# Hybrid decoder step on one core: outputs gated behind the next unit's mask, one product for the scores of first tiles, sample products in pairs, spatial products after the attention products

## Chip, cores and metric

One core of a Trainium2 chip runs the whole step as one launch. The metric is the device time in microseconds, a median over runs. One further execution was recorded by the hardware profiler; all rows below are from it.

## What is computed (reference, cut)

```python
def hybrid_layer(x, attend, ...):        # x: 512 prompt rows, and 8 x 4 sample rows, of 1024
    z = rms_norm(x, g_pre) @ w_in        # 1024 -> 3072 columns: q 512, k 256, v 256, ga 512, u 512, vs 512, gg 512
    att = attend(q, k, v)                # 8 heads of 64 on 4 kv heads, causal; samples: top 3 of 4 past blocks of 256
    u = gelu(u); v = group_layer_norm(gelu(vs), g_sgu)
    mixed = einsum('gts,bcsgd->bctgd', tril(w_sp), chunks_of_128(v)) + b_sp
    mix = concatenate([att * silu(ga), u * mixed * silu(gg)])
    y = x + rms_norm(mix @ w_out, g_post)
```

For the 512 prompt rows the block selection keeps all past blocks, so the prompt's attention is plain causal attention over up to four key blocks of 128. The new rows of k, v and of the normalised v are outputs too.

## The kernel before, in words

The kernel is written by hand, engine by engine. One list of steps (`schedule`, with the helper `after(h, steps)`) is walked by all engines; each engine issues its own part of every step in this order, and semaphores join them. So an engine is a strict queue: a step that waits holds everything behind it on that engine.

**Z halves.** The input projection has 24 column tiles of 128. Each is computed in two halves of the tokens (256 and 288 columns), h = 0 to 47. Float values are split into a high part in a rounded format and a low part, so every product takes three matmuls (high by high, low by high, high by low): 24 matmuls for a Z half. From h = 30 on, every Z half is followed by a slice of the prompt's attention.

**Units.** There are 16 units u = (kv head, query tile i of 128), each with two heads g and i + 1 key blocks; u modulo 4 is i. Unit u goes through the halves like this:

- h = 30 + u: `PSC` u, the scores on TensorE into PSUM tile S (k high, then k low; at least 256 columns wide), the mask with the row's extreme on VectorE (L1312), the exponential on ScalarE (L976). `PN` u: reciprocal of the sum on VectorE (L1318, L1319). `PS` u: normalisation on ScalarE (L985).
- h = 31 + u: `PTR` u, transposes of the probabilities on TensorE (L1438) into the banks T, their high part by ScalarE (L995), the low part by VectorE (L1325), which frees the bank.
- h = 32 + u: `PPV` u, products with v (L1662). `ATT` u: ScalarE copies half of the output to SBUF (L1003), VectorE adds the halves (L1334, twice) and multiplies by the gate (L1339). The first units share one PSUM bank O for this, from unit 5 on there are two.

In every half VectorE also takes the gate of the Z half just done (`ZE`, L1156).

**Banks T.** All transposes and spatial products use T[n % 2] with n counted in schedule order (`T_OF`). `bank_free(engine, n)` waits until use n - 2 has been read; the reader of each use stands in `T_FREED_BY`. A PTR takes two uses (one per head), SP and DOT one.

**Other steps in the region.** `SP` gp (L1672): spatial products of one pair of channel groups for all four chunks, read by VectorE (L1346, L1350). `SPS`: the same for the samples. `LNM`: a VectorE multiplication of 128x512 in the layer norm of v (L1302), then one on GpSimd. `DOT` 1: transposes of the samples' attention output, copied by VectorE (L1278). `AS`: the samples' gate.

**Output stage.** `MIX` k half: high and low part of the mixed activations (ScalarE, VectorE). `Y` c, c = 0 to 3: first 512 output columns, 24 matmuls each (L1476 to L1478) for k = 2c, 2c + 1 and four token tiles. `YS` p: the samples' product, unsplit 32-bit (L1696), on w_out as loaded. `Y2` tt: last 512 columns. Pieces of w_out are split by ScalarE and VectorE in the steps named by `OUT_SPLITS`; the DMA for pieces 4, 5 waits for YS 0, that for 6, 7 for YS 1. `YF` and `YH` fold the samples' parts and take squares.

The order of one half before:

```python
        if spread and spread != [0]:
            after(h, ("SP", spread[0]))
        if spread == [0]:
            after(h, ("PSC", u), ("SP", 0), ("PN", u), ("PPV", u - 2), ("PTR", u - 1))
```

SP 0, 1, 2 belong to h = 43, 45, 47.

Of the kernel before, what the change touches and what calls it, by code (L numbers as in the profile page):

```python
# [35 lines left out]
f32r = mybir.dt.float32r  # L36
bf16 = mybir.dt.bfloat16
i32 = mybir.dt.int32
ALU = mybir.AluOpType
# [3 lines left out]
P = 128  # L43
D = 1024
KD = D // P
SEQ, DEC_B, DEC_T = 512, 8, 4
# [5 lines left out]
HEADS, KVH, HD = 8, 4, 64  # L52
# [5 lines left out]
NEG = -1.0e30  # L58
# [18 lines left out]
WARM = (4, 1, 1, 3)  # L77
UNITS = [(kvh, i) for kvh in range(KVH) for i in range(4)]
HALF_ORDER = [(0, 0), (1, 0), (2, 0), (0, 1), (1, 1), (2, 1)] + [(n, half) for n in range(3, NT) for half in range(2)]
HALF_AT = {nh: h for h, nh in enumerate(HALF_ORDER)}  # L80


def schedule():

    s = [("XT", tt) for tt in range(TT)]
    side = {}

    def after(n, *steps):
        side.setdefault(n, []).extend(steps)


    for m, h in enumerate((3, 4, 5, 6, 10, 11, 12, 13, 15, 16, 17, 18, 21, 22, 23, 24)):
        after(h, ("KTR", m))
    after(6, ("WT",))
    after(8, ("WB",))
    after(9, ("DSC", 0), ("DSC", 1))
    after(12, ("KOW",))
    after(14, ("DSC", 2), ("DSC", 3), ("DOWN",))
    after(15, ("OWN",), ("DSM", 0))
    after(17, ("DEX", 0))  # L100
    after(16, ("KVN", 4), ("KVN", 0))
    for n, h in enumerate((17, 20, 22)):
        after(h, ("KVN", 1 + n))
    for j in range(2):
        after(22 + j, ("KTB", j))
        after(34 + j, ("KTD", j))
    after(19, ("DPT", 0))
    after(20, ("DSC", 4), ("DSC", 5), ("DPV", 0, 0), ("DPV", 0, 1))
    after(22, ("DPV", 0, 2), ("DPV", 0, 3))
    after(24, ("DPV", 0, 4), ("DPV", 0, 5))  # L110
    after(27, ("DEX", 1))
    for n, h in enumerate((24, 25, 27, 28)):
        after(h, ("VSN", n))
    after(25, ("DSC", 6), ("DSC", 7), ("DPV", 0, 6), ("DPV", 0, 7))
    after(26, ("DOD", 0), ("DSM", 1))
    after(28, ("DOT", 0))
    after(30, ("DPT", 1))
    for pg in range(8):
        after(31 + pg // 2, ("DPV", 1, pg))
    after(29, ("VSN", 4))  # L120
    for n, tt in enumerate((4, 0, 1, 2, 3)):
        after(33 + 2 * n, ("LNM", tt))
    after(35, ("DOD", 1))
    after(36, ("DOT", 1))
    after(40, ("AS",))
    first = 30
    for h in range(first, 2 * NT):
        u = h - first
        spread = [gp for gp in range(3) if h == 2 * TILE_OF["gg", gp] + 3]
        if spread and spread != [0]:  # L130
            after(h, ("SP", spread[0]))
        if spread == [0]:
            after(h, ("PSC", u), ("SP", 0), ("PN", u), ("PPV", u - 2), ("PTR", u - 1))
        else:
            if u < 2:
                after(h, ("GTA", u), ("PSC", u), ("GTH", u), ("PN", u))
            elif u < len(UNITS):
                after(h, ("PSC", u), ("PN", u))
            if 1 <= u < len(UNITS) + 1:
                after(h, ("PTR", u - 1))  # L140
            if 2 <= u < len(UNITS) + 2:
                after(h, ("PPV", u - 2))
        after(h, ("ZE", h // 2, h % 2))
        if u < len(UNITS):
            after(h, ("PS", u))
        if 2 <= u < len(UNITS) + 2:
            after(h, ("ATT", u - 2))
        if u == 2:
            after(h, ("LN",))
    after(2 * NT - 2, ("MIX", 0, 0), ("MIX", 1, 0))  # L150
    for h, (n, half) in enumerate(HALF_ORDER):
        s.append(("Z", n, half))
        if h < first:
            s.append(("ZE", n, half))
        s += side.get(h, [])
    s += [("MIX", 0, 1), ("MIX", 1, 1), ("MIX", 2, 0), ("MIX", 2, 1), ("MIX", 3, 0), ("MIX", 3, 1)]
    s += [("SP", 3), ("SPS",), ("YS", 0), ("Y", 0), ("MIX", 4, 0), ("MIX", 4, 1), ("MIX", 5, 0), ("MIX", 5, 1),
          ("YS", 1), ("Y", 1), ("MIX", 6, 0), ("MIX", 6, 1), ("MIX", 7, 0), ("MIX", 7, 1),
          ("YF", 0), ("Y", 2), ("YS", 2), ("Y", 3), ("YS", 3), ("YH",), ("YF", 1)]
    s += [("Y2", tt) for tt in Y_ORDER]  # L160
    return s

# [30 lines left out]

OUT_SPLITS = {("Y", 0): [1], ("Y", 1): [2, 4], ("Y", 2): [3, 5], ("Y", 3): [6], ("YS", 3): [7]}
SPLIT_ORDER = list(range(NT + 1)) + [NT + c for s_ in OUT_SPLITS.values() for c in s_]
GATE_HALVES = [2 * n + half for n, o in enumerate(ORDER) if o[0] in ("ga", "gg") for half in range(2)]

# [58 lines left out]
def build(nc, x_prompt, x_sample, cache_k, cache_v, page_table, g_pre, w_in, g_sgu, w_spatial,  # L258
# [13 lines left out]
    with ExitStack() as ctx:  # L272
# [11 lines left out]
        def place(name, shape, dt, at):  # L284
            return nc.alloc_sbuf_tensor_at(name, shape, dt, offset=at)
# [23 lines left out]
        R_Q = region(32768)  # L309
        x_sb = place("x_sb", [P, TT, D], fp32, R_Q)  # L310
        xn = place("xn", [P, 3, D], fp32, R_Q + 20480)
        q_st = place("q_st", [P, HEADS, SEQ], f32r, R_Q)
        k_hi = place("k_hi", [P, KVH, SEQ], f32r, R_Q + 16384)
        k_lo = place("k_lo", [P, KVH, SEQ], f32r, R_Q + 24576)
        x_res = place("x_res", [P, TT, D], fp32, R_Q)
        y_part = place("y_part", [SMP, 3, 512], fp32, R_Q + 20480)
        y_sum = place("y_sum", [SMP, 2, 512], fp32, R_Q + 26624)
# [26 lines left out]
        probs = place("probs", [P, 2, 2, SEQ], fp32, R_D)  # L344
# [16 lines left out]
        causal = small("causal", [P, SEQ], bf16)  # L361
# [34 lines left out]
        nmax = small("nmax", [P, 2, 2])  # L396
# [12 lines left out]
        def psum(name, cols):  # L409
# [4 lines left out]
        S = psum("S", 1024)  # L414
# [3 lines left out]
        Y = [[Z[0][:, :], S[:, 0:512], S[:, 512:1024], Z[1][:, :], O[0][:, :]],  # L418
             [T[1][:, :], O[1][:, :], Z[0][:, :], None, T[0][:, :]]]
# [58 lines left out]
        psc = sem("psc")  # L478
        p_masked = sem("p_masked")
# [579 lines left out]
        def _(dve):  # L1059
# [32 lines left out]
            for s in SCHEDULE:  # L1092
                kind = s[0]
                if kind == "XT":
                    tt = s[1]
# [13 lines left out]
                elif kind == "Z":  # L1109
                    if next_split(*s[1:]) is not None and lo_by(next_split(*s[1:])) == "dve":  # L1110
                        split_lo(next_split(*s[1:]))
                    if s[1] == TILE_OF["u", 3]:
                        half, h = s[2], HALF_AT[s[1], s[2]]
# [4 lines left out]
                elif kind == "ZE":  # L1118
                    n, half = s[1], s[2]
                    h = HALF_AT[n, half]  # L1120
# [26 lines left out]
                    elif what in ("ga", "gg"):  # L1147
                        g = GATE_HALVES.index(h)
# [26 lines left out]
                elif kind == "WB":  # L1175
                    n = T_OF[s]
# [9 lines left out]
                elif kind == "KVN":  # L1186
                    tt = s[1]
# [115 lines left out]
                elif kind == "PSC":  # L1303
# [5 lines left out]
                        dve.wait_ge(t_full, T_OF["PTR", u - 2] + 2)  # L1309
                    for g in range(2):  # L1310
                        dve.wait_ge(psc, 2 * u + g + 1)
                        nc.vector.tensor_tensor_reduce(probs[:, u % 2, g, 0:keys], S[:, g * 512:g * 512 + keys], causal[:, SEQ - keys:SEQ],  # L1312
                                                       -1.0, -4 * NEG, ALU.add, ALU.min, accum_out=nmax[:, u % 2, g:g + 1]).then_inc(p_masked, 1)
                elif kind == "PN":
# [5 lines left out]
                elif kind == "PTR":  # L1320
                    u, n = s[1], T_OF[s]
                    blocks = UNITS[u][1] + 1
                    for g in range(2):
# [2 lines left out]
                                                T[(n + g) % 2][:, 0:blocks * P].rearrange("p (j q) -> p j q", q=P),  # L1326
                                                pT_hi[:, u % 2, 0:blocks, g, :].bitcast(fp32), ALU.subtract)\
                            .then_inc(t_free["dve"], 1)
                elif kind == "ATT":
                    u = s[1]  # L1330
                    kvh, i = UNITS[u]
                    dve.wait_ge(o_hi, u + 1)
# [100 lines left out]
        def _(pe):  # L1433
# [47 lines left out]
            for s in SCHEDULE:  # L1481
# [142 lines left out]
                elif kind == "PSC":  # L1624
# [7 lines left out]
                    for g in range(2):  # L1632
                        if u:
                            pe.wait_ge(p_masked, 2 * u - 1 + g)
                        out = S[:, g * 512:g * 512 + keys]
                        q = q_st[:, 2 * kvh + g, i * P:(i + 1) * P]
                        mm(out, q, k_hi[:, kvh, 0:keys], start=True, stop=False)  # L1637
                        mm(out, q, k_lo[:, kvh, 0:keys], start=False, stop=True).then_inc(psc, 1)  # L1638
                elif kind == "PTR":
# [118 lines left out]
```

## Time and profile before

| | |
|---|---|
| median of 3 runs | 276.41 us (276.36 to 278.03) |
| profiled execution | 276.48 us, span 274.8 us |
| TensorE busy, share of the span | 267.4 us, 97% |
| VectorE | 190.8 us, 69% |
| ScalarE | 167.2 us, 61% |
| GpSimd | 85.1 us, 31% |
| chain that ended last | TensorE 82%, ScalarE 10%, VectorE 5% |

The span runs from the first to the last instruction of the record; 1.7 us lie around it. The matmul busy time counts matmuls that overlap in the array, so what a matmul costs is read from the distance between starts. Lines carry the start in us from the span's start, then the duration.

### The profile page before, as it was taken

The numbers are of one execution on the slowest core, as the hardware profiler recorded it, in microseconds if no ns is written. First come the engines' busy times: TensorE is split into PE (matmuls) and PEld (weight loads), VectorE is DVE, ScalarE is ACT, GpSimd is POOL, SyncE is SP. The second block draws the span as 40 slices with busy tenths as digits, with TensorE's granted clock in tenths as the row PEclk, the third lists the DMA queues.
The fourth block names the chain that finished last, engine by engine and source line by source line (L and its number), as shares of the span: only waits on it lengthen the run. The fifth ranks groups of instructions, "written<-read, shape, count | busy, mean of one in ns | idle before, by whom it ended". The sixth has DMA issues, their size and how long they took to land.

```text
span 274.8 us, 6135 instructions
## 1 busy us (share of the span) xinstructions
PE 267.4 (97%) x2127; PEld 235.8 (86%) x2127; DVE 190.8 (69%) x491; ACT 167.2 (61%) x387; POOL 85.1 (31%) x100
## 2 busy tenths in 40 slices
PE   7999999999999999999999999999999999999992
PEld 2799998998997888999788999998999976668892
DVE  4795896599835446857667877877967894818772
ACT  5974569531693323196989677787776644537621
POOL 4576604310302032324143973534251410000000
PEclk9999999999999999999999999999999999999998
DMA  7999997469898978604482318013028204040053
GB/s 242 320 254 219 215 249 144 144 180 276 232 313 232 312 233 280 220 0 156 140 247 85 67 19 263 1 35 120 0 67 327 89 1 153 10 145 0 21 191 115
DMA packets 31026, 43.39 MB, mean 158 GB/s; under 512 B 3043, under 2 KB 23523, under 8 KB 30996
## 3 DMA queue, kind: packets, MB, share of 16 engines
q1 hardware_dynamic: 27266, 29.76, 38.1%
q0 software_dynamic: 3728, 13.24, 16.0%
q8 instruction: 17, 0.28, 0.5%
q14 instruction: 13, 0.11, 0.1%
q10 hardware_dynamic: 2, 0.00, 0.0%
HBM read 39.59 MB, written 3.41 MB: 156 GB/s over the span
## 4 chain that ended last, share of the span: by engine, by line
PE 82%; ACT 10%; DVE 5%; issue 2%; DVEq 0%; POOL 0%; ACTq 0%; POOLq 0%
PE Z L1521 13%; PE Z L1522 12%; PE Z L1526 12%; PE T L1438 4%; PE O L1598 3%; PE S L1563 3%; PE O L1662 2%; ACT probs L976 2%; PE Z L1476 2%; PE S L1478 2%; PE S L1477 2%; PE S L1476 2%; PE Z L1478 2%; PE Z L1477 2%; PE S L1637 2%
## 5 line engine op out<-in xcount | busy, mean ns | idle before, releaser
L1521 PE MATMUL Z<-act_hi,w_hi 128*128 128x288 f32 (+1 forms) x344 | 89.7, 293 | 0.4 <-ACT zvs L900 0.3
L1522 PE MATMUL Z<-act_lo,w_hi 128*128 128x288 f32 (+1 forms) x344 | 88.1, 288 | 0.0
L1521 PEld LDWEIGHTS Z<-act_hi,w_hi 128*128 128x128 f32 x344 | 64.7, 188 | 2.7 <-issue 1.7
L1522 PEld LDWEIGHTS Z<-act_lo,w_hi 128*128 128x128 f32 x344 | 64.8, 188 | 0.0
L711 POOL TENSOR_TENSOR w_lo<-w_raw,w_hi 128x1024 fp32r<-128x1024 f32 x16 | 38.3, 2396 | 55.3 <-ACT w_hi L823 55.3
L1526 PE MATMUL Z<-act_hi,w_lo 128*128 128x256 f32 (+1 forms) x336 | 48.9, 288 | 0.0
L1526 PEld LDWEIGHTS Z<-act_hi,w_lo 128*128 128x128 f32 x336 | 44.9, 188 | 0.0
L823 ACT ACTIVATE w_hi<-w_raw 128x1024 fp32r<-128x1024 f32 x32 | 33.6, 1052 | 15.0 <-DMA w_raw<-in_w_out 10.0
L1070 DVE TENSOR_TENSOR w_lo<-w_raw,w_hi 128x1024 fp32r<-128x1024 f32 x15 | 18.3, 1224 | 16.2 <-ACT w_hi L823 16.2
L976 ACT ACTIVATE probs<-probs,nmax 128x128 f32<-128x128 f32 (+3 forms) x32 | 17.7, 555 | 12.6 <-DVE nmax L1312 12.5
L1197 DVE STREAM_TRANSPOSE kT<-k_ring 128x1024 f32<-128x1024 f32 x16 | 19.8, 1235 | 0.5 <-PE S L1563 0.2
L719 POOL DMA_DIRECT2D w_raw<-in_w_in x10 | 9.3, 927 | 33.0 <-DVE w_lo L1070 29.3
L985 ACT ACTIVATE probs<-probs,rsum 128x128 f32<-128x128 f32 (+3 forms) x32 | 16.2, 556 | 0.2
L1312 DVE CUSTOM_DVE_ANT_0 probs<-S,causal 128x128 f32<-128x128 f32 (+3 forms) x32 | 14.3, 484 | 2.6 <-PE S L1638 2.6
L1325 DVE TENSOR_TENSOR pT_lo<-T,pT_hi 128x128 fp32r<-128x128 f32 (+3 forms) x32 | 14.2, 484 | 1.4 <-ACT pT_hi L995 0.9
L1334 DVE TENSOR_TENSOR O<-O,o_tmp 64x128 f32<-64x128 f32 x32 | 9.5, 296 | 6.9 <-ACT o_tmp L1003 6.2
L1438 PE MATMUL T<-ident,probs 128*128 128x128 f32 x80 | 12.1, 276 | 0.5 <-ACT probs L985 0.3
L995 ACT ACTIVATE pT_hi<-T 128x128 fp32r<-128x128 f32 (+3 forms) x32 | 11.9, 422 | 0.4 <-PE T L1438 0.4
L804 POOL TENSOR_TENSOR zu<-zu,zgg 128x544 f32<-128x544 f32 x4 | 5.4, 1354 | 20.3 <-DVE zgg L1156 20.3
L1662 PE MATMUL O<-pT_hi,v_st 128*128 128x256 f32 x40 | 11.6, 317 | 0.0
L900 ACT ACTIVATE zvs<-Z 128x256 f32<-128x256 f32 (+1 forms) x8 | 3.1, 396 | 13.8 <-PE Z L1526 13.8
L1438 PEld LDWEIGHTS T<-ident,probs 128*128 128x128 f32 x80 | 9.2, 140 | 2.3 <-ACT probs L985 1.3
(279 smaller groups left out, 556.1 us busy)
## 6 DMA issues: line engine op xcount, KB each, us to landing
w_raw<-in_w_in POOLq DMA_DIRECT2D x10, 1024.0 KB, 7.8
k_ring<-in_cache_k SPq DMA_DIRECT2D x64, 128.0 KB, 4.8
v_ring<-in_cache_v SPq DMA_DIRECT2D x64, 128.0 KB, 3.2
w_raw<-in_w_out SPq DMA_DIRECT2D x8, 512.0 KB, 4.4
x_sb<-in_x_prompt SPq DMA_DIRECT2D x4, 512.0 KB, 4.7
w_raw<-in_w_in SPq DMA_DIRECT2D x4, 512.0 KB, 7.2
x_res<-in_x_prompt SPq DMA_DIRECT2D x4, 512.0 KB, 5.3
out<-y_sb SPq DMA_DIRECT2D x8, 256.0 KB, 2.1
```

The source lines that it names most:

```text
L711: nc.gpsimd.tensor_tensor(w_split_tile(False, n), w_tile(n), w_split_tile(True, n).bitcast(fp32), ALU.subtract)\
L823: nc.scalar.activation(w_split_tile(True, n), w_tile(n), ACT.Copy).then_inc(w_hi_done, 1)
L976: ins = nc.scalar.activation(part, part, ACT.Exp, scale=-1.0, bias=nmax[:, u % 2, g:g + 1], accum_out=psums[:, u % 2, g:g + 1])
L985: nc.scalar.activation(part, part, ACT.Copy, scale=rsum[:, u % 2, g:g + 1]).then_inc(p_norm[g], 1)
L1070: nc.vector.tensor_tensor(w_split_tile(False, n), w_tile(n), w_split_tile(True, n).bitcast(fp32), ALU.subtract)\
L1197: nc.vector.transpose(kT[:, m // 2 % 2, m % 2, :, :, :].rearrange("p q a j -> p (q a j)"), k_slot(m).rearrange("p q c -> p (q c)")).then_i ...
L1312: nc.vector.tensor_tensor_reduce(probs[:, u % 2, g, 0:keys], S[:, g * 512:g * 512 + keys], causal[:, SEQ - keys:SEQ], -1.0, -4 * NEG, ALU. ...
L1438: return nc.tensor.transpose(T[n % 2][0:out_rows, col:col + rows], in_, ident[0:rows, 0:rows])
L1521: mm(out, wh[:, k, :], act_hi[:, k, cols], start=(k == 0), stop=False)
L1522: mm(out, wh[:, k, :], act_lo[:, k, cols], start=False, stop=False)
L1526: last = mm(out, wl[:, k, :], act_hi[:, k, cols], start=False, stop=(k == KD - 1))
L1662: last = mm(O[o_bank(u)][:, 0:256], v_st[:, j, kvh, :], part[:, u % 2, j, :, :].rearrange("p g q -> p (g q)"), start=(j == 0 and e == 0), ...
```

## The change

- `PSC` for i = 0: k high and k low of the first key block lie side by side (`k_both`), so one product per head gives both partial scores in 256 columns; VectorE adds them (with the causal mask on one) before the masked minimum.
- `ATT` is divided: ScalarE's copy stays, VectorE's sum and gate become `ATD`. For units 4 to 14 ATD u - 3 stands between the mask and the reciprocals of unit u; units 0 to 3 and 15 keep it behind ATT.
- `SP` 0, 1, 2 stand behind PTR, PPV and ZE of their half. LNM moves from the start of halves 33 to 41 to their end, DOT 1 and AS to the end of theirs.
- YS 0 and YS 1 stand together behind Y 0, YS 2 and YS 3 behind Y 3; the splits of w_out are dealt out anew.

```diff
+ATT_LATE = 4
-    for n, tt in enumerate((4, 0, 1, 2, 3)):
-        after(33 + 2 * n, ("LNM", tt))
     after(35, ("DOD", 1))
-    after(36, ("DOT", 1))
-    after(40, ("AS",))
     first = 30
     for h in range(first, 2 * NT):
         u = h - first
         spread = [gp for gp in range(3) if h == 2 * TILE_OF["gg", gp] + 3]
-        if spread and spread != [0]:
+        if u < 2:
+            after(h, ("GTA", u), ("PSC", u), ("GTH", u), ("PN", u))
+        elif u < len(UNITS):
+            after(h, ("PSC", u), *([("ATD", u - 3)] if u - 3 >= ATT_LATE else []), ("PN", u))
+        else:
+            after(h, ("ATD", u - 3))
+        if 1 <= u < len(UNITS) + 1:
+            after(h, ("PTR", u - 1))
+        if 2 <= u < len(UNITS) + 2:
+            after(h, ("PPV", u - 2))
+        after(h, ("ZE", h // 2, h % 2))
+        if spread:
             after(h, ("SP", spread[0]))
-        if spread == [0]:
-            after(h, ("PSC", u), ("SP", 0), ("PN", u), ("PPV", u - 2), ("PTR", u - 1))
-        else:
-            if u < 2:
-                after(h, ("GTA", u), ("PSC", u), ("GTH", u), ("PN", u))
-            elif u < len(UNITS):
-                after(h, ("PSC", u), ("PN", u))
-            if 1 <= u < len(UNITS) + 1:
-                after(h, ("PTR", u - 1))
-            if 2 <= u < len(UNITS) + 2:
-                after(h, ("PPV", u - 2))
-        after(h, ("ZE", h // 2, h % 2))
         if u < len(UNITS):
             after(h, ("PS", u))
         if 2 <= u < len(UNITS) + 2:
             after(h, ("ATT", u - 2))
+            if u - 2 < ATT_LATE or u - 2 == len(UNITS) - 1:
+                after(h, ("ATD", u - 2))
         if u == 2:
             after(h, ("LN",))
+        if u in (3, 5, 7, 9, 11):
+            after(h, ("LNM", (4, 0, 1, 2, 3)[(u - 3) // 2]))
+        if u == 6:
+            after(h, ("DOT", 1))
+        if u == 10:
+            after(h, ("AS",))
...
-    s += [("SP", 3), ("SPS",), ("YS", 0), ("Y", 0), ("MIX", 4, 0), ("MIX", 4, 1), ("MIX", 5, 0), ("MIX", 5, 1),
-          ("YS", 1), ("Y", 1), ("MIX", 6, 0), ("MIX", 6, 1), ("MIX", 7, 0), ("MIX", 7, 1),
-          ("YF", 0), ("Y", 2), ("YS", 2), ("Y", 3), ("YS", 3), ("YH",), ("YF", 1)]
+    s += [("SP", 3), ("SPS",), ("Y", 0), ("MIX", 4, 0), ("MIX", 4, 1), ("MIX", 5, 0), ("MIX", 5, 1),
+          ("YS", 0), ("YS", 1), ("Y", 1), ("MIX", 6, 0), ("MIX", 6, 1), ("MIX", 7, 0), ("MIX", 7, 1),
+          ("YF", 0), ("Y", 2), ("Y", 3), ("YS", 2), ("YS", 3), ("YH",), ("YF", 1)]
...
-OUT_SPLITS = {("Y", 0): [1], ("Y", 1): [2, 4], ("Y", 2): [3, 5], ("Y", 3): [6], ("YS", 3): [7]}
+OUT_SPLITS = {("Y", 0): [1], ("Y", 1): [2], ("Y", 2): [3, 4], ("Y", 3): [5, 6], ("YS", 2): [7]}
...
+                        if keys == P:
+                            part = probs[:, u % 2, g, 0:P]
+                            link(nc.vector.tensor_tensor(part, S[:, g * 512:g * 512 + P], causal[:, SEQ - P:SEQ], ALU.add))
+                            nc.vector.tensor_tensor_reduce(part, S[:, g * 512 + P:g * 512 + 2 * P], part,
+                                                           -1.0, -4 * NEG, ALU.add, ALU.min, accum_out=nmax[:, u % 2, g:g + 1]).then_inc(p_masked, 1)
+                            continue
...
+                        if i == 0:
+                            mm(out, q, k_both[:, :, kvh, 0:P], start=True, stop=True).then_inc(psc, 1)
+                            continue
```

## Rows read from the trace of the kernel before

**Rows 1.** Page, busy us (share of the span) and instructions; granted clock by slice
```profile
PE 267.4 (97%) x2127; PEld 235.8 (86%) x2127; DVE 190.8 (69%) x491; ACT 167.2 (61%) x387; POOL 85.1 (31%) x100
...
PEclk9999999999999999999999999999999999999998
```

**Rows 2.** Chain that ended last, about 189: start us, us, what
```profile
188.96 0.72 ACT probs L985
...
189.73 0.33 PE T L1438
```

**Rows 3.** TensorE timeline: start us, us, what [idle before <-releaser]
```profile
189.10 0.28 PE L1638 MATMUL S<-k_lo,q_st 128*128 128x256 f32 x1
189.73 1.27 PE L1438 MATMUL T<-ident,probs 128*128 128x128 f32 x8 [0.35 <-ACT probs L985]
...
150.19 1.04 PE L1438 MATMUL T<-ident,probs 128*128 128x128 f32 x8
...
169.91 1.18 PE L1438 MATMUL T<-ident,probs 128*128 128x128 f32 x8
...
211.26 1.26 PE L1438 MATMUL T<-ident,probs 128*128 128x128 f32 x8
```

**Rows 4.** Timeline of TensorE and VectorE about DOT 1, and four transposes elsewhere
```profile
160.40 0.91 PE L1438 MATMUL T<-ident,probs 128*128 128x128 f32 x4
...
180.03 0.60 PE L1438 MATMUL T<-ident,probs 128*128 128x128 f32 x4
...
159.90 0.85 DVE L1278 COPY q_s<-T 64x32 f32<-64x32 f32 x4
```

**Rows 5.** VectorE timeline in half 41 (unit 11)
```profile
184.60 0.62 DVE L1334 TENSOR_TENSOR O<-O,o_tmp 64x128 f32<-64x128 f32 x2 [0.60 <-ACT o_tmp L1003]
...
185.46 0.68 DVE L1302 TENSOR_TENSOR vn<-vn,ln_rstd 128x512 f32<-128x512 f32 x1
186.06 0.68 DVE L1312 CUSTOM_DVE_ANT_0 probs<-S,causal 128x512 f32<-128x512 f32 x1
...
188.72 1.02 DVE L1325 TENSOR_TENSOR pT_lo<-T,pT_hi 128x384 fp32r<-128x384 f32 x2
```

**Rows 6.** VectorE timeline in half 39 (unit 9)
```profile
176.53 0.42 DVE L1312 CUSTOM_DVE_ANT_0 probs<-S,causal 128x256 f32<-128x256 f32 x1
...
178.39 0.47 DVE L1325 TENSOR_TENSOR pT_lo<-T,pT_hi 128x128 fp32r<-128x128 f32 x2
```

**Rows 7.** TensorE timeline in half 43 (unit 13, SP 0)
```profile
194.75 0.28 PE L1637 MATMUL S<-k_hi,q_st 128*128 128x256 f32 x1
194.87 0.28 PE L1638 MATMUL S<-k_lo,q_st 128*128 128x256 f32 x1
...
195.32 1.09 PE L1672 MATMUL T<-wspT,vn 128*64 128x128 f32 x16
196.34 0.39 PE L1662 MATMUL O<-pT_hi,v_st 128*128 128x256 f32 x1
...
197.40 0.38 PE L1438 MATMUL T<-ident,probs 128*128 128x128 f32 x2
```

**Rows 8.** TensorE timeline in half 45 (unit 15, behind SP 1)
```profile
206.15 0.50 PE L1637 MATMUL S<-k_hi,q_st 128*128 128x512 f32 x1
...
207.19 0.82 PE L1438 MATMUL T<-ident,probs 128*128 128x128 f32 x6
207.76 0.36 PE L1662 MATMUL O<-pT_hi,v_st 128*128 128x256 f32 x1
```

**Rows 9.** TensorE timeline about YS 1
```profile
226.62 0.40 PE L1478 MATMUL Z<-w_lo,act_hi 128*128 128x512 f32 x1
226.94 1.07 PE L1696 MATMUL O<-w_raw,zgg 128*32 128x512 f32 x8
227.94 0.50 PE L1476 MATMUL Z<-w_hi,act_hi 128*128 128x512 f32 x1
228.28 0.40 PE L1477 MATMUL Z<-w_hi,act_lo 128*128 128x512 f32 x1
```

More of the change, by code:

```diff
@@ L312, in build @@
         q_st = place("q_st", [P, HEADS, SEQ], f32r, R_Q)
-        k_hi = place("k_hi", [P, KVH, SEQ], f32r, R_Q + 16384)
-        k_lo = place("k_lo", [P, KVH, SEQ], f32r, R_Q + 24576)
+        k_both = place("k_both", [P, 2, KVH, SEQ], f32r, R_Q + 16384)
+        k_hi, k_lo = k_both[:, 0, :, :], k_both[:, 1, :, :]
         x_res = place("x_res", [P, TT, D], fp32, R_Q)
@@ L1328, in _ @@
                             .then_inc(t_free["dve"], 1)
-                elif kind == "ATT":
+                elif kind == "ATD":
                     u = s[1]
```

## Prediction

> **What bounds the kernel now.** I read the page first: its engine table and its slices. TensorE is busy for 97% of the span at full clock, VectorE for 69% [rows 1]. So nearly all of the 274.8 us are TensorE's own work, and an edit is worth only what it does to that work or to the few gaps in it. Next I read the chain that ended last. Through most of the span it runs on TensorE, but between 160 and 190 us it alternates between ScalarE and VectorE: there the softmax of a unit is as long as TensorE's work beside it, and at its end a normalisation on ScalarE releases TensorE's transposes [rows 2]. TensorE's timeline shows the gaps. The last score product of unit 12 is issued at 189.10, the transposes of unit 11 at 189.73: 0.63 us where the pitch of such products is 0.12, so 0.5 us lost. Eight transposes without a wait take 1.04 us; this group takes 1.27, two others 1.18 and 1.26: 0.6 us more between them [rows 3]. A fourth gap is of another kind: four transposes at 160.40 take 0.91 us where an undisturbed four take 0.60, because their PSUM bank still holds the samples' outputs, which VectorE reads until 160.75 [rows 4].
>
> Why the softmax is late stands on VectorE's timeline: before the mask of unit 11 (186.06) it sums and gates unit 9's output, three instructions from 184.60 to 185.46, and multiplies a row of the layer norm, 0.6 us more [rows 5].
>
> **Part by part.** The sum is made against the profiled execution, 276.48 us with its 274.8 us span; the median of the runs is 276.41.
>
> *Scores of the first tiles.* Units 0, 4, 8, 12 have one key block. Before, each head takes two products of 256 columns at a pitch of 0.12 us [rows 7]; after, one. Two products less per unit: 0.24 us each, 0.94 in all. In exchange VectorE adds the halves first. The new addition is like the 128-column subtractions, two in 0.47 us [rows 6]; with the wait between them I take 0.38 us per head, 0.77 per unit, 3.1 us in all. At units 8 and 12 the moved gating leaves room, so this costs nothing (without the room, up to 0.5 us each). At unit 0 VectorE still has the gelu of the last u tile behind the mask, and at unit 4 outputs still share one PSUM bank, so that the next product with v waits for the gating: there I expect about 0.25 us of waiting each, which eats the gain. Net gain 0.5 us; bounds 0 and 0.94.
>
> *Gating behind the next mask (units 4 to 14).* It takes 0.86 us from before the mask to after it [rows 5], into a time in which VectorE waits for the exponentials anyway. The multiplications of the layer norm now stand before the short masks, not before the long ones. The mask of a long unit then starts when its scores land, up to 0.86 + 0.6 = 1.4 us sooner, so the normalised probabilities are there before TensorE asks: the gaps of [rows 3], 0.5 + 0.6 = 1.1 us, should go. What is late next: the reciprocals of the sums now stand behind the gating, some 0.5 us later against their exponentials. They are covered by ScalarE's copies of the transposed probabilities, which stand before its normalisation and are about as long as VectorE's low parts of the same blocks (0.47 us for one block, 1.02 for three [rows 5, 6]), and by 0.4 to 0.6 us of slack between the norms and the transposes of a long unit: the mask ends 1.3 us sooner than before, of which the gap of [rows 3] takes 0.5 and the reciprocals 0.2 to 0.4. If that cover fails it costs 0.5 us in each of three long units.
>
> *Samples' transpose (DOT 1) behind the unit's work.* The 0.31 us of [rows 4] go. Its four copies (0.85 us) now precede the long mask of unit 7; a long mask can start some 1.4 us sooner than it did (above), which is more than they take. The multiplication AS, one short instruction, is likewise covered.
>
> *Samples' products in pairs.* A switch between the 32-bit exact products and the rounded ones costs on both sides: the last Y product before YS takes 0.32 us to the next issue, the first after it 0.34, where 0.235 is the pitch [rows 9]: 0.19 per round trip. YS 2 and YS 3 together save one. YS 0 had followed SPS, of its own kind, so there is no saving at the first pair. The w_out load that waits for YS 0 starts some 6 us later, behind Y 0 (YS 1 stood at 226.94 [rows 9]), and its pieces are multiplied only in Y2, four Y steps later: free. SP 2 behind the last product with v, next to SP 3, saves a round trip too: 0.19. Sum 0.4 us; bounds 0.2 and 0.6. Y 0 now starts 1.0 us sooner after the last Z; the mixing it needs is then done 1 us before its third tile asks.
>
> *Spatial products last (SP 0, SP 1): the new waits.* The T banks alternate, and a use waits until the use two before it was read. Before, SP 0 and SP 1 come ahead of the unit's transposes, so their bank was freed a half tile ago. After, SP 0 stands right behind the transposes of unit 12 and the product with v of unit 11. Two uses before it is head 0 of these very transposes, which VectorE frees only after it has masked unit 13, gated unit 10, taken two reciprocals and done the low part. Everything of TensorE stands behind this wait, the next Z half first.
>
> SP 0's price: from the start of a two-block mask to the end of that low part [rows 6] shows 178.39 + 0.24 - 176.53 = 2.1 us, and the gating in between adds about 0.45: 2.55. The mask starts 0.5 us after the first score product (0.12 to the second of head 0, 0.28 until that is through, 0.1 for the signal); so the bank is free at 3.1 us. TensorE is there after the scores (0.47), two transposes (0.13) and eight products with v (1.06) [rows 7]: 1.66. **1.4 us lost.** SP 1's: unit 15 has four blocks. From its kind of mask to the first low part (three blocks) [rows 5] shows 188.72 + 0.51 - 186.06 = 3.2 us, with 0.2 for the gating 3.4 (ScalarE, with its longer exponentials, covers the rest), from 0.8 us after the first score product (0.34 + 0.40 and a signal): 4.2. TensorE arrives after scores of 4 x 0.235, transposes of 0.57 and four products with v of 0.14: 2.06 [rows 8]. **2.1 us lost.** The kind switches beside SP 0 and SP 1 stay as many, but two of them now lie in the wait, so I subtract 0.1 each: 3.3 us. Bounds: 2.2, if the gating hides entirely and the low part is early, and 4.3, if VectorE comes half a microsecond late to both masks. SP 2's bank was freed a half tile ago: no wait; SPS waits for SP 2's read, ready as TensorE comes.
>
> Sum: -0.5 - 1.1 - 0.3 - 0.4 + 3.3 = +1.0; with 0.2 for what the restarts add, +1.2. 276.4 + 1.2 = **277.6 us**.
>
> **The rivals.** (A) *The bank waits don't bind*, the rest comes as worked out: 276.4 - 2.3 = 274.1. For it speaks that VectorE's mask will start early; against it that the low part stands four steps behind the mask in VectorE's order, and the program can't overtake. Partial hiding lies between.
>
> (B) *The late reciprocals take the gating's place* (slower): ScalarE waits at its normalisation, and the transposes of units 7, 11, 15 come 0.5 us late each, while none of the gaps in [rows 3] closes (1.1 us kept). 277.6 + 1.5 + 1.1 = 280.2. It decides once the reciprocals end after ScalarE's copies of the block before by more than those 0.4 to 0.6 us. Against it: for long units the copies before the norm are of three blocks, and by the sums above head 0's reciprocal is done some 0.5 us before they end.
>
> (C) *Clock.* In the trace the granted clock stays at 1.00, the full 2.4 GHz level [rows 1], but past its first 2 us the waits view has no gap of TensorE longer than 0.4 us, so one of 2 us is not shown. If the clock fell to 1.2 GHz after SP 1's wait, one Z half of 24 products at 0.12 us would take 2.9 us more: 280.5. The Trainium skill, "TensorE: Matmul & The Clock Gate", Part 1, has the gate fall back to half rate after an idle window; no run here shows it yet.
>
> (D) *It doesn't do what it says:* everything small, waits and gains both half: 276.4 to 277.
>
> **How the numbers follow.** My forecast holds 0.62 (its own range 276.4 to 279.0: the sum's bounds, of which not all end together), A with partial hiding 0.17, B 0.12, C 0.03, D 0.06. The 80% range reaches from A's 274.1 to 279.1 and leaves out B and C and half of A's lower side. 1% is 2.8 us, about what a measurement of this kernel tells from no change. Faster than 273.65: only A with all bounds at their best, 0.05. Slower than 279.17: B, C and the forecast's tail, 0.14. Within: 0.81.
>
> **What would show it.** Right: TensorE idle by about 1.4 us before the first L-line of SP and 2.1 before the second, the releaser the low-part subtraction on VectorE; the groups of eight transposes at 1.04 us; the four at 0.60; scores of units 0, 4, 8, 12 in two products; masks of long units starting within 0.9 us of the scores. Wrong: SP 0 and SP 1 issued without idle time (A); exponentials done and ScalarE idle before L985, released by a reciprocal (B); a granted clock under 1.00 after either wait (C). A new wait in the output stage, at Y 1 or YS 1, would be one I have not seen: the margins there are 1.0 and 1.3 us.

## Result and the profile after

The changed kernel takes 281.24 us in the median (279.73 to 282.38, 6 runs), the kernel before 276.67 (6 runs): a ratio of 1.0149, 95% interval 1.0123 to 1.0175. It is slower by 1.5%, where 277.6 was forecast and 279.1 was the upper end. The profiled execution took 281.37 us with a span of 279.4.

The page, the rows that answer to [rows 1]:

```profile
PE 266.9 (96%) x2119; PEld 237.1 (85%) x2119; DVE 191.6 (69%) x499; ACT 167.9 (60%) x387; POOL 86.0 (31%) x100
...
PEclk9999999999999999999999979999999999999998
```

TensorE has eight products less and is busy for 0.5 us less, so most of the lost time lies in gaps. And one slice of the granted clock is not full: the 24th, from 161 to 168 us. The waits view of TensorE names the gaps (total us, times, longest):

```profile
PE T L1686 <- DVE pT_lo L1335: 3.2, 2, 1.9
PE T L1448 <- DVE pT_lo L1335: 2.2, 1, 2.2
```

L1686 is SP, L1448 a transpose, L1335 VectorE's low part. Two of the three waits were forecast. The chain up to SP 0 (start us, us, what; the second mask and the second addition are left out here) shows the first as it was worked out: scores, two masks, gating of unit 10, reciprocals, low part, and only then the spatial product:

```profile
197.86 0.42 DVE probs L1322
...
198.67 0.30 DVE O L1344
...
199.33 0.29 DVE zga L1349
...
200.05 0.29 DVE pT_lo L1335
...
200.39 0.32 PE T L1686
```

TensorE stood still for 1.27 us before it (1.4 forecast) and for 1.89 us before SP 1 (2.1 forecast). The third wait was not seen: DOT 1, in the timeline of TensorE and then of VectorE in half 36:

```profile
160.40 0.60 PE L1448 MATMUL T<-ident,probs 128*128 128x128 f32 x4
160.75 0.36 PE L1676 MATMUL O<-pT_hi,v_st 128*128 128x256 f32 x1
...
163.48 0.44 PE L1448 MATMUL T<-ident,od 128*128 128x128 f32 x2 [2.25 <-DVE pT_lo L1335]
```

```profile
160.20 0.68 DVE L1306 TENSOR_TENSOR vn<-vn,ln_rstd 128x512 f32<-128x512 f32 x1
160.80 0.55 DVE L1322 CUSTOM_DVE_ANT_0 probs<-S,causal 128x384 f32<-128x384 f32 x1
...
163.00 0.76 DVE L1335 TENSOR_TENSOR pT_lo<-T,pT_hi 128x256 fp32r<-128x256 f32 x2
```

The four transposes at 160.40 are back to 0.60 us, as forecast from [rows 4], but the samples' transposes, now behind them, use the bank that head 0 of these transposes fills. They wait until VectorE has masked unit 6 and taken the low part of unit 5. Behind the wait the Z half is slow. The windows view of TensorE (stretch; length; busy us and products; granted clock; DMA share; GB/s):

```profile
163.50:167.00 3.50, 3.50 (x17) 0.60 0.04 5
```

Sixteen products that took 2.11 us before now take 3.58: the granted clock had fallen from the 2.4 to the 1.2 GHz level, and came back within the half. Half by half, worked out from the starts of the first score products in the two timelines:

| stage, us | before | after | what |
|---|---|---|---|
| halves 30 to 35 | 31.90 | 31.50 | fewer score products in 30 and 34 |
| half 36 | 4.93 | 8.77 | DOT 1's wait, slow clock |
| half 37 | 4.89 | 4.88 | |
| halves 38 to 42 | 25.31 | 23.97 | gaps gone, fewer score products |
| half 43 | 5.71 | 7.05 | SP 0's wait |
| 44 to the first Y product | 20.71 | 20.97 | SP 1's wait 1.9; less: YS 0 moved away 1.0; SP 2 about 0.35, unit 15's transposes 0.2 |
| first Y product to the end | 53.6 | 54.1 | YS 0 added 1.0, so 0.5 gained |
| sum, from the first score product | 147.0 | 151.2 | |

The first score product itself came at 127.72 and 128.19. In all profiled executions below it lay between 127.6 and 130.2, depending on waits in the loading stretch before 85 us, whose steps the edits don't touch. I therefore compare the single profiles from this product on (**attention to end**; before 147.0, which some expectations below round to 147.1), and leave the whole time to the timed runs where there are several.

The gaps inside the groups of eight transposes are gone, in the units 7, 11 and 15 that [rows 3] shows:

```profile
173.58 1.04 PE L1448 MATMUL T<-ident,probs 128*128 128x128 f32 x8
...
192.52 1.04 PE L1448 MATMUL T<-ident,probs 128*128 128x128 f32 x8
...
217.00 1.04 PE L1448 MATMUL T<-ident,probs 128*128 128x128 f32 x8
```

### The profile page after: what moved, and what is told of

Same layout as the page of the kernel before. It is cut to its first block, busy times and chain, and to the rows that moved or that the text cites. A ratio compares the mean times of both kernels' runs of the same rounds, so it can differ in the third digit from the quotient of the medians.

```text
span 279.4 us, 6127 instructions
## 1 busy us (share of the span) xinstructions
PE 266.9 (96%) x2119; PEld 237.1 (85%) x2119; DVE 191.6 (69%) x499; ACT 167.9 (60%) x387; POOL 86.0 (31%) x100
## 4 chain that ended last, share of the span: by engine, by line
PE 74%; SPq 12%; DVE 4%; issue 4%; DMA 3%; ACT 2%; DVEq 0%; POOL 0%; POOLq 0%
PE Z L1531 11%; PE Z L1532 11%; PE Z L1536 10%; SPq L615 5%; PE T L1448 4%; SPq L626 4%; PE O L1676 3%; DMA v_ring<-in_cache_v 3%; SPq L605 2%; PE Z L1486 2%; PE S L1488 2%; PE S L1486 2%; PE S L1487 2%; PE Z L1488 2%; PE Z L1487 2%
## 5 line engine op out<-in xcount | busy, mean ns | idle before, releaser
L1531 PE MATMUL Z<-act_hi,w_hi 128*128 128x288 f32 (+1 forms) x344 | 91.1, 297 | 0.4 <-ACT zvs L904 0.3
L1532 PE MATMUL Z<-act_lo,w_hi 128*128 128x288 f32 (+1 forms) x344 | 89.5, 291 | 0.0
L1531 PEld LDWEIGHTS Z<-act_hi,w_hi 128*128 128x128 f32 x344 | 65.6, 191 | 3.1 <-issue 2.0
L1532 PEld LDWEIGHTS Z<-act_lo,w_hi 128*128 128x128 f32 x344 | 65.7, 191 | 0.0
L715 POOL TENSOR_TENSOR w_lo<-w_raw,w_hi 128x1024 fp32r<-128x1024 f32 x16 | 39.0, 2443 | 44.8 <-ACT w_hi L827 44.6
L1322 DVE CUSTOM_DVE_ANT_0 probs<-S,causal 128x256 f32<-128x256 f32 (+2 forms) x24 | 12.4, 554 | 12.9 <-PE S L1652 12.9
L1335 DVE TENSOR_TENSOR pT_lo<-T,pT_hi 128x128 fp32r<-128x128 f32 (+3 forms) x32 | 14.1, 484 | 1.7 <-ACT pT_hi L999 1.5
L918 ACT ACTIVATE th<-Z 128x256 f32<-128x256 f32 (+1 forms) x16 | 6.4, 397 | 12.8 <-PE Z L1536 12.7
L796 POOL TENSOR_TENSOR vn<-vn,g_sgu_bc 128x512 f32<-128x512 f32 (+1 forms) x5 | 6.4, 1283 | 20.4 <-DVE vn L1306 20.4
L1448 PE MATMUL T<-ident,probs 128*128 128x128 f32 x80 | 11.4, 273 | 0.0
```

What stands on the lines that cost most here:

```text
L715: nc.gpsimd.tensor_tensor(w_split_tile(False, n), w_tile(n), w_split_tile(True, n).bitcast(fp32), ALU.subtract)\
L1335: nc.vector.tensor_tensor(pT_lo[:, u % 2, 0:blocks, g, :], T[(n + g) % 2][:, 0:blocks * P].rearrange("p (j q) -> p j q", q=P), pT_hi[:, u ...
L1448: return nc.tensor.transpose(T[n % 2][0:out_rows, col:col + rows], in_, ident[0:rows, 0:rows])
L1531: mm(out, wh[:, k, :], act_hi[:, k, cols], start=(k == 0), stop=False)
L1532: mm(out, wh[:, k, :], act_lo[:, k, cols], start=False, stop=False)
```

## Experiments

### 1. DOT 1 back at the start of half 36

```diff
     after(35, ("DOD", 1))
+    after(36, ("DOT", 1))
...
-        if u == 6:
-            after(h, ("DOT", 1))
```

> The changed kernel with one step moved back: DOT 1 at the start of half 36, as before the change. Theory (bank rule and clock): DOT 1 behind unit 5's transposes waited 2.25 us for VectorE to free a T bank, and the granted clock then fell for one Z half (3.58 us for 16 products where 2.11 is normal). Without it half 36 goes from 8.77 back to about 4.9 us, the granted clock stays 1.00, and the time is about 3.8 us less than the changed kernel's 281.2: about 277.4, a ratio to before of 1.003. Rival (the clock falls from other causes, run by run): half 36 only gives back its 2.2 us, the clock still falls somewhere in the attention stretch, 279. Rival (the loss lies in the DMA of the value cache that ended late before 103 us): 281 or 280.7.

Measured: attention to end 148.2 us (148.18), 3.0 less than the changed kernel; half 36 takes 5.6 us (4.9 expected), the clock is full through the attention. The gain lies behind the first score product, so the value cache's load was not the cause. The median of 4 timed runs is 279.83 us (ratio 1.0094, 1.0059 to 1.0129), above the 277.4 expected. Two things bear on it. Two of the four had a mean granted clock of 0.988 and 0.989 (280.08 and 279.59 us), the one at 1.00 took 278.24; so the clock probably fell in this kernel too, whose long waits are those before SP 0 and SP 1, but these executions have no trace that shows where. And the profiled execution, 280.25, had its first score product 2.5 us late, at 130.2, with waits of 1.2 and 0.7 us in the loading stretch. Why the load was late is open. The wait that is left in half 36, in this kernel's waits view (total us, times, longest):

```profile
PE T L1447 <- DVE q_s L1281: 0.8, 1, 0.8
```

Before the change this was 0.31 us [rows 4]. The layer norm row that the change moved to the end of half 35 now stands directly before the samples' copies (start 162.19, copies 162.79 to 163.63), so the bank is read later. But it is not the whole: from the first of these four transposes to the product behind them it is 0.66 us before the change and 1.31 here; with the late gating and layer norm rows alone (run 8) it is 0.88, with the first tiles' edit alone (run 7) 1.08. The two shares, 0.22 and 0.42, make up all but 0.01 of the 0.65. The bank theory holds, and VectorE, late from two other parts of the change, comes on top of it.

### 2. Products before DOT 1's wait, twice

```diff
+                    pe.wait_ge(od_done, r + 1)
+                    if r:
+                        for _ in range(20):
+                            mm(O[1][:, 0:256], act_hi[:, 0, 0:P], act_hi[:, 1, 0:256], start=True, stop=True)
                     bank_free(pe, n)
-                    pe.wait_ge(od_done, r + 1)
```

> The changed kernel with 20 idle-filling products (256 columns, into a free output bank) on TensorE just before DOT 1 of half 36, so that TensorE works through most of the wait instead of standing still; all results stay the same. If the clock falls because TensorE stood still there, it stays at 1.00, the Z half behind has its 2.1 us for 16 products, and the time is some 1.5 us less than the changed kernel's: 279.7; the transposes still start at about 163.4. If the clock falls for another reason, it falls here too and the time is 281.2 or more.

> The version with products before DOT 1 once more, unchanged. If TensorE's standing still is what lets the clock fall, the clock is full again and half 36 takes 7.26 us. A slow clock behind the filled wait would say that the idle time isn't the cause.

Both times the clock is full behind the filled wait and half 36 takes 7.26 us, 1.51 less than 8.77. The windows of the first:

```profile
163.50:167.00 3.50, 3.50 (x26) 1.00 0.18 37
```

In the second execution the clock fell later, behind SP 1's unfilled wait of 1.89 us:

```profile
211.00:214.50 3.50, 3.36 (x26) 0.62 1.02 408
214.50:218.00 3.50, 3.50 (x29) 0.89 0.16 63
```

and the stretch from unit 15's scores to the first Y product grew from 16.39 to 17.91 us, again 1.5. So its attention to end is 151.2 like the changed kernel's, the first one's 149.7. The median of the first's 4 timed runs, 280.46, lies between what the two profiles give; its ratio is 1.015 (1.0118 to 1.0183). Filling one wait does not reliably win the 1.5 us as long as others stand.

### 3. The spatial products in front again

```diff
+        if spread and spread != [0]:
+            after(h, ("SP", spread[0]))
...
+        elif spread == [0]:
+            after(h, ("PSC", u), ("SP", 0), ("ATD", u - 3), ("PN", u))
...
+        if spread == [0]:
+            after(h, ("PPV", u - 2), ("PTR", u - 1))
```

> The changed kernel with SP 0, 1 and 2 moved back: SP 0 between scores and products with v of half 43, SP 1 and 2 at the start of halves 45 and 47. Theory: the two bank waits (1.27 and 1.89 us idle in the changed kernel) go, SP 2's saved round trip (0.19) is lost and some 0.1 of kind switches comes back: 281.2 - 2.9 = 278.3, with DOT 1's wait and the slow clock behind it unchanged. Rival (with the gating behind the mask, the scores of unit 15 come late again when SP 1 is in front): only 1.5 to 2 us less, 279.5.

Measured: no wait before SP 0 and SP 1, half 43 back at 5.71, attention to end 147.3: 3.9 less than the changed kernel. Of these 1.5 are the clock, which stayed full here although DOT 1 waited for 2.24 us as before; 2.4 are the spatial products, not the full 3.16 of the two waits. The rest comes back in front: SP 2 beside SP 3 had saved 0.35 in all, unit 15's transposes take 1.27 us again for 1.04, and 0.2 is lost before the first Y product. Median 277.18 (10 runs; 278.3 was expected, with the clock falling), ratio 1.0025 (0.9999 to 1.005). Three of the ten had a mean clock of 0.988 to 0.993 and took 278.5 to 281.6, the others 276.6 to 277.6.

### 4. Both in front

> Both moved back at once, so that what is left of the change is: one product for the scores of first tiles, the gating behind the next mask, the later layer norm multiplications, the samples' products in pairs. Theory (waits add up): 281.2 - 3.8 - 2.9 = 274.5, a ratio to before of 0.992. If the waits hid each other: 276. If the late gating or the longer first-tile masks cost TensorE something of their own, no better than before, 276.5.

The edits of 1 and 3 together. Attention to end 145.8: 5.4 less than the changed kernel, against 3.0 + 2.4 = 5.4 from the two alone with the clock counted once. The waits add up. The median is 276.31 (10 runs) and misses the 274.5 expected, which had subtracted 3.8 and 2.9 where 3.0 and 2.4 came. Its ratio is 0.9978 (0.9952 to 1.0004): a gain that the timed runs don't separate from none, and less than the 1.2 us that the profiles show from the first score product on. This kernel's profile too has a late first score product (129.9); how often that happens in the timed runs is not known.

### 5. DOT 1 at the start of half 37

```diff
     after(35, ("DOD", 1))
+    after(37, ("DOT", 1))
```

> Both steps moved back, but DOT 1 to the start of half 37 instead of 36, where TensorE has four wide score products to issue before the second head's transposes ask for the bank. Theory: the 0.78 us idle that the version with DOT 1 in half 36 shows (bank still read by the copies) goes, half 36 falls from 5.6 to about 4.7 us, half 37 grows by 0.15; from the first score product to the end 145.0 us (before 147.1, with DOT 1 in half 36 145.8). Median about 275.6, a ratio of 0.994 to before. Rival (the copies make the mask of unit 7 late): half 38 grows by 0.3 to 0.5 and the gain is only 0.3.

Attention to end 144.8 (145.0 expected), half 36 4.71, half 37 4.97, half 38 unchanged at 5.03; the waits view has no wait of TensorE left in the attention stretch. Median 274.81, ratio 0.9923 (0.9893 to 0.9954). The rival falls.

### 6. SP 1 and SP 2 behind the last product with v

```diff
+        if u == len(UNITS) + 1:
+            after(h, ("SP", 1), ("SP", 2))
```

> As the version with DOT 1 in half 37, but SP 1 and SP 2 both behind the last product with v, next to SP 3; SP 0 in front as before. Theory: no bank wait, two round trips between the kinds of products saved (0.4 us), the mask of unit 15 no longer behind SP 1's reads (0.2 us): 144.4 us from the first score product to the end. Rival (VectorE has two more reads of 1.4 us in the output stage): SPS waits 0.4 us for its bank and Y 1 for the second piece of w_out, and it is no better than the version with SP 1 and SP 2 in front, 145.0 or more.

Attention to end 144.2. The wait that the rival named is there, in this kernel's waits view:

```profile
PE T L1697 <- DVE sp_sum L1360: 0.5, 1, 0.5
```

SPS waits 0.46 us for its bank, and the version is still 0.6 us shorter. Median 274.44, ratio 0.9903 (0.9874 to 0.9933): the lowest median of this study, though the timed runs alone don't separate it from run 5. "Spatial products last" pays where the units' transposes are over, and costs where they still run.

### 7. The scores of first tiles alone

> The kernel before with one part of the change alone: one product of 256 columns per head for the scores of first tiles and the extra addition on VectorE. Two products at a pitch of 0.118 us less in halves 30, 34, 38, 42. If TensorE alone counts, each of these four stages is 0.24 us shorter. If the longer mask (0.3 us more per head) makes VectorE late, halves 34, 38 and 42, or the ones behind them, give it back: 0 to 0.1 gained each, since without the late gating the softmax is the longer chain there. I expect 0.2 in halves 30 and 34 and none in 42, 146.5 us from the first score product to the end (before 147.1).

Attention to end 147.75: 0.7 longer than before, not 0.6 shorter. Halves 30 and 34 are 0.24 us shorter as expected, but half 36 has 0.54 us idle at the samples' copies (0.12 before), half 43 is 0.39 longer, all of it at the two transposes of unit 12, again a first tile (0.54 us to the next product, where it was 0.14), and the waits view has this for half 42:

```profile
PE T L1444 <- ACT probs L985: 1.0, 1, 1.0
```

1.02 us before the transposes of unit 11, where it was 0.35. The mask of unit 11 starts 2.63 us after its first score product, 2.19 before the edit: VectorE is further behind. That the extra additions of unit 8, two of 0.3 us, brought it there, with the gating still in front of the mask, is the likely reason and was not isolated. Products saved on TensorE turn into waits, and more. The edit pays only together with the late gating.

### 8. The late gating and layer norm rows alone

> The gating behind the next mask and the later layer norm multiplications alone (DOT 1 in half 36 and the spatial products in front as before, two products for the scores of first tiles, output stage as before). Theory: the idle time before unit 11's transposes (0.5 us) and the 0.6 us inside three groups of eight transposes go; half 38 is 0.1 and half 42 0.7 us shorter than before. Against it the 0.78 us idle at DOT 1 that the version with both steps moved back shows instead of 0.31: if the late layer norm row causes it, it is here too. 146.6 us from the first score product to the end.

Attention to end 146.8, 0.2 less than before. Two of the three gaps go (half 42: 5.26 for 6.00; half 38: 5.26 for 5.40), half 36 is 0.22 longer. The third, at unit 15's transposes, stays (TensorE's timeline of this run):

```profile
211.85 1.26 PE L1446 MATMUL T<-ident,probs 128*128 128x128 f32 x8
```

The group takes 1.26 or 1.27 us in every profile with SP 1 in front of unit 15's scores (before, runs 3, 4, 5, 7, 8, 11) and 1.03 or 1.04 in every one without. So it is SP 1's place and not the gating that holds it: VectorE reads SP 1's bank (here from 206.85) before it masks unit 15 (at 208.19). A further 0.45 us is a wait for a w_out load before YS 3, which the kernel before did not have in its profile; without it, 146.4.

### 9. The gating of units 10 and 12 behind the low parts

```diff
+            late = u - 3 >= ATT_LATE and u not in (13, 15)
+            after(h, ("PSC", u), *([("ATD", u - 3)] if late else []), ("PN", u))
...
             after(h, ("PTR", u - 1))
+        if u in (13, 15):
+            after(h, ("ATD", u - 3))
```

> The changed kernel with the gating of units 10 and 12 behind the low parts of halves 43 and 45 instead of between mask and reciprocals; SP 0 and SP 1 stay behind the transposes. It splits the two waits: if the gating's 0.9 us on VectorE counted in full, the idle times before SP 0 and SP 1 fall from 1.27 and 1.89 to 0.4 and 1.0 us; if, as in the forecast's sum, it lay partly under the exponentials, they fall by 0.45 and 0.2, to 0.8 and 1.7. The rest is mask, exponential, copy and low part. DOT 1's wait stays at 2.25.

The two waits are 0.94 and 1.83 us: the gating's share was 0.33 and 0.06, since most of it lay beside the exponentials. The rest is the softmax itself, so moving the gating cannot cure the waits. DOT 1's wait was 2.24, and the clock fell behind it again (half 36: 8.77).

### 10. The changed kernel once more

> The changed kernel once more, unchanged, for the clock behind DOT 1's wait. Half 36 takes 8.77 us if the granted clock falls again and 7.26 if it doesn't (as in the version with only the spatial products moved back, which had the same 2.24 us of idle time and a full clock). In four of the six recorded executions of the changed kernel the mean clock was 0.989 to 0.991, so I expect 8.77 with a chance of two in three.

Half 36 took 8.74 us with 2.23 us of wait, attention to end 151.2. Its windows again:

```profile
163.50:167.00 3.50, 3.50 (x19) 0.60 0.12 29
```

### 11. The new output order alone

> The kernel before with the new output order alone: YS 0 behind Y 0, YS 2 and YS 3 together, the splits of w_out dealt out anew. One round trip between the kinds of products less: 0.19 us from the first Y product to TensorE's end plus YS 0, 147.08 - 0.19 = 146.9 us from the first score product to the end. If the later loads of w_out hold something up: 147.3 or more, with idle time before YS 3 or inside Y2.

Attention to end 146.6, 0.47 less than before where 0.19 was expected. The gain is in both pairs. TensorE's timeline of the changed kernel about the first:

```profile
231.10 1.06 PE L1710 MATMUL O<-w_raw,zga 128*32 128x512 f32 x8
231.98 1.04 PE L1710 MATMUL O<-w_raw,zgg 128*32 128x512 f32 x8
232.96 0.50 PE L1486 MATMUL Z<-w_hi,act_hi 128*128 128x512 f32 x1
```

The pair takes 1.86 us, two single groups 2.00 (226.94 to 227.94 in [rows 9] is one of them), and the Y products beside them take 22.67 for 22.88. The samples' products differ from the Y products in number format and in tile width (128*32 for 128*128 in the rows), so no run shows which of the two a switch costs for.

## Why the prediction was wrong

The direction, and the mechanism of the two waits that were forecast, were right; a third wait and the clock behind it were missing from the sum. Point by point, in the prediction's order:

- *Bounds now.* Right in the main: TensorE's order and its gaps decide, and the softmax chain was late. But the reading of [rows 3] put all three long groups of transposes down to the gating and the layer norm row. That holds for units 7 and 11; unit 15's group was held by SP 1 in front of it (run 8).
- *Scores of the first tiles.* 0.5 us was taken; halves 30, 34, 38 and 42 are 0.24 shorter each, and the waits of 0.25 feared at units 0 and 4 came to 0.06 and 0.16 at the transposes behind them: 0.7. That this gain rests on the late gating was said, and run 7 shows it, more sharply: alone it loses 0.7.
- *Gating behind the mask.* 1.1 us was taken and 0.9 measured (run 8: 0.14 in half 38, 0.74 in half 42). The 0.2 at unit 15 came too, but from moving SP 1. The reciprocals' cover held; rival B did not happen.
- ***Samples' transpose (DOT 1) behind the unit's work.*** The failed step. It said that the 0.31 us of [rows 4] go and that VectorE's copies are covered. They were. But the bank rule that the same text applies to SP 0 and SP 1 holds for DOT 1 too: behind unit 5's transposes it takes the bank of their head 0. That cost 2.25 us of idle time, and in most recorded executions 1.5 us of slow clock behind it. Counted over halves 35 and 36, the step cost 3.7 us where -0.3 was taken: 4.0 us too little. From the first score product on the change costs 4.2 us where 1.2 was forecast, so the other terms came out about 1 us better together. (The median misses by 3.6, 281.2 for 277.6; in the profiles 0.5 of it lies ahead of the first score product.) Runs 1, 3, 4 and 5 show it.
- *Samples' products in pairs.* Together with SP 2 0.4 us was taken. The order alone gives 0.5 (run 11): the prediction counted one round trip, and the first pair gains too. SP 2's place gives 0.35, where 0.19 was taken.
- *Spatial products last.* The waits were forecast at 1.4 and 2.1 us and measured at 1.27 and 1.89. 3.3 us was taken for the step, less 0.19 for SP 2; measured as a whole it costs 2.4 (run 3), since the order with SP 1 and SP 2 in front has losses of its own that the sum did not have: at unit 15's transposes and before the first Y product. The gating's share of the waits was taken as 0.45 and 0.2 and was 0.33 and 0.06 (run 9).

Rival A fell with the two waits. Rival C was given 0.03 and came true, at another wait and at half its price: 1.5 us, because the clock came back within the half, not 2.9. It was priced for SP 1's wait only. With a third wait in the sum its chance should have been larger. Without the slow clock the changed kernel would have come near 279.7, as its one execution at a mean clock of 1.00 did: still above the range, so as far as one execution shows, DOT 1's wait alone was enough to miss it.

The terms as measured in the profiles: first tiles -0.7, gating -0.9, DOT 1 with its clock +3.7, spatial products +2.4, output order -0.3 (run 3 against before; the 0.5 of run 11 less 0.2 lost before the first Y product). They give +4.2, which is what the two profiles differ by from the first score product on (151.2 less 147.0).

The clock itself. It fell behind DOT 1's unfilled wait of 2.2 us in three of four profiles (the changed kernel twice, run 9; not in run 3), behind SP 1's wait of 1.8 to 1.9 us in one of six, behind SP 0's of 0.9 to 1.3 us in none of six. It did not fall where TensorE had been kept busy (run 2, twice), nor in the attention stretch of any kernel without these waits. These are few executions; the timed ones, of which only the mean clock is known, agree. The kernel before lies at 0.995 to 1.00 in all 30 timed beside the runs below. The changed kernel's first six have 0.989, 0.989, 0.990, 0.991 with 280.72 to 282.38 us, 0.996 with 281.1, and 1.000 with the fastest, 279.73. The Trainium skill, "TensorE: Matmul & The Clock Gate", Part 1, has the gate set by how busy TensorE has lately been and independent of the kernel's own start, so that the same kernel meets it at different points. That agrees with the same wait of 2.2 us being followed by either level (half 36 at 8.77 us in the changed kernel, at 7.26 in run 3). What decides it in one execution was not tried, nor whether the length of the wait or the work around it makes the difference between DOT 1 and SP 1.

## What to carry to other kernels

Where buffers rotate in program order, moving a step changes which use it waits for. For every step that is moved, name the use two before its new place and who frees that, and do it for all moved steps, not only for the one in the title: the cheapest-looking one cost most here. A step that takes a rotating bank belongs in front of the group whose bank it would inherit, or behind the last of such groups (run 6). And shorter work on the bounding engine pays only if the engine that must answer it has room; here the late gating had to make that room first.

## What the runs showed of the hardware beyond that

- A wait of about 2 us of TensorE can cost 1.5 us more, because the granted clock falls to 1.2 GHz for part of the work behind it; the same wait was followed by a fall in some executions and by none in others. Some 20 otherwise useless products in the wait kept it full (7.26 for 8.77 us in half 36, in both executions).
- Two groups of eight samples' products back to back take 0.93 us each instead of 1.00.
- The loading stretch, in which the kernels have the same steps, put the first score product at 127.6 to 130.2 us; differences below 1% need many runs, or a comparison from a fixed product on.
